# A two-block model kernel with GpSimd's DMA descriptor ring cut to 4 KB and its SBUF space given to three buffer rings

### What does this kernel compute?

```python
def peer_ffn(h, wq, sub_keys, u, v):
    def block(start):                      # 128 tokens
        ...
        top, pos = lax.top_k(cand, PEER_TOPK)
        eid = jnp.take_along_axis(cand_id, pos, axis=-1).reshape(PEER_BLOCK, PEER_HEADS * PEER_TOPK)
        g = jax.nn.softmax(top, axis=-1).reshape(PEER_BLOCK, PEER_HEADS * PEER_TOPK).astype(xb.dtype)
        act = jax.nn.gelu(jnp.einsum('td,ted->te', xb, u[eid]))
        return jnp.einsum('te,ted->td', g * act, v[eid])
```

### What was edited?

GpSimd's DMA descriptors are kept in a ring in SBUF, 16 KB of each partition by default. The change asks for 4 KB. The 12 KB hold one more part in `W` (4 KB), and one more slot in each of `W_hi` and `W_lo` (8 KB). Since the row slots `rows_b` lie over `W_hi` and `W_lo`, they become four, and the ring of rows has nine slots. The buffer `sum_in`, which lies there too in the first block, has four slots in place of three. VectorE still makes the first three parts of `W_lo`, which is what FIRST_LOWS says.

```diff
-RAW_RING, SPLIT_RING = 6, 3
-RING = 8
+RAW_RING, SPLIT_RING = 7, 4
+FIRST_LOWS = 3
+RING = 9
+DMA_SCRATCH = 4096
...
-        rows_b = nc.alloc_sbuf_tensor_at("rows_b", [P, 3, 2 * D], F32, offset=wl_at)
+        rows_b = nc.alloc_sbuf_tensor_at("rows_b", [P, 4, 2 * D], F32, offset=wl_at)
...
-        rows = [rows_a[:, i, :] for i in range(3)] + [rows_b[:, i, :] for i in range(3)] + [rows_c[:, i, :] for i in range(2)]
+        rows = [rows_a[:, i, :] for i in range(3)] + [rows_b[:, i, :] for i in range(4)] + [rows_c[:, i, :] for i in range(2)]
...
-            lows = [SPLIT_RING]
-            po.wait_ge(S_("lo_made"), SPLIT_RING)
+            lows = [FIRST_LOWS]
+            po.wait_ge(S_("lo_made"), FIRST_LOWS)
...
-                    skipped = SPLIT_RING if n == tile_no["z_qk"] else begin
+                    skipped = FIRST_LOWS if n == tile_no["z_qk"] else begin
...
-    nc = bacc.Bacc("TRN2", target_bir_lowering=False, num_devices=1)
+    nc = bacc.Bacc("TRN2", target_bir_lowering=False, num_devices=1, dynamic_dma_scratch_size=DMA_SCRATCH)
```

### Where does the old version spend its time?

The page is one execution under the profiler, slowest core; times in us unless marked ns, Lnnn a source line. Parts: engine busy times, 40 slices in busy tenths (PEclk is TensorE's granted clock), DMA queues, the critical chain, the costliest instruction groups (busy, mean ns, idle before and its releaser), DMA issues.

```text
span 2316.2 us, 25022 instructions
## 1 busy us (share of the span) xinstructions
PE 2031.3 (88%) x8348; PEld 1266.5 (55%) x8348; DVE 1502.3 (65%) x3789; ACT 766.5 (33%) x1771; POOL 926.2 (40%) x688
## 2 busy tenths in 40 slices
PE   7999999999998999997779987869999878777776
PEld 4855589878776555442346554624565546332322
DVE  5777523144324678986777776868876667877655
ACT  2323244344131333333333332233324322333332
POOL 2721368776421333343433333233323332444442
PEclk9999999999999999999989999989999989999999
DMA  8556455555425999999999999999999999999996
GB/s 317 217 190 213 163 184 193 196 197 201 145 101 172 424 422 415 423 388 420 423 419 393 420 422 421 415 413 390 423 388 388 377 420 367 398 416 422 409 425 292
DMA packets 139761, 777.34 MB, mean 336 GB/s; under 512 B 15512, under 2 KB 17688, under 8 KB 73072
## 3 DMA queue, kind: packets, MB, share of 16 engines
q0 software_dynamic: 79248, 559.83, 59.0%
q1 hardware_dynamic: 60240, 215.86, 25.1%
q10 hardware_dynamic: 144, 0.05, 0.0%
HBM read 774.62 MB, written 1.06 MB: 335 GB/s over the span
## 4 chain that ended last, share of the span: by engine, by line
PE 48%; DMA 23%; DVE 22%; ACT 4%; issue 2%; POOL 1%; SPq 0%; DVEq 0%; ACTq 0%; POOLq 0%
PE banks L955 15%; PE banks L844 15%; DMA rows_c<-in_uv,p_eid 10%; PE banks L992 7%; DMA rows_b<-in_uv,p_eid 5%; DMA arena<-in_uv,p_eid 5%; DMA W<-in_weights 3%; PE banks L1201 2%; DVE rows_b L2518 2%; DVE arena L2518 2%; DVE rows_c L2518 2%; DVE arena L2031 2%; PE banks L1431 2%; ACT arena L1628 1%; DVE arena L2287 1%
## 5 line engine op out<-in xcount | busy, mean ns | idle before, releaser
L955 PE MATMUL banks<-arena 128*128 128x512 f32 x712 | 348.5, 627 | 95.7 <-ACT arena L1637 95.6
L791 POOL DMA_INDIRECT arena<-in_uv,p_eid x192 | 221.9, 1156 | 492.4 <-PE banks L955 396.8
L724 POOL TENSOR_TENSOR W_lo<-W,W_hi 128x1024 fp32r<-128x1024 f32 x131 | 324.1, 2483 | 175.9 <-ACT W_hi L1575 126.9
L955 PE MATMUL banks<-rows_b,arena 128*128 128x512 f32 x668 | 326.2, 628 | 55.7 <-ACT arena L1637 55.7
L791 POOL DMA_INDIRECT rows_b<-in_uv,p_eid x192 | 211.3, 1101 | 307.9 <-PE banks L955 235.3
L1626 ACT ACTIVATE arena<-arena 128x2 f32<-128x2 f32 x256 | 52.0, 203 | 842.4 <-DVE arena L2037 841.8
L2518 DVE SCALAR_TENSOR_TENSOR rows_b<-rows_b,H 128x1024 f32<-128x1024 f32 x192 | 232.7, 1224 | 109.1 <-DMA rows_b<-in_uv,p_eid 107.4
L2518 DVE SCALAR_TENSOR_TENSOR arena<-arena,H 128x1024 f32<-128x1024 f32 x192 | 232.9, 1225 | 93.2 <-DMA arena<-in_uv,p_eid 89.7
L955 PEld LDWEIGHTS banks<-arena 128*128 128x128 f32 x712 | 133.9, 198 | 270.6 <-issue 145.2
L955 PE MATMUL banks<-rows_c,arena 128*128 128x512 f32 x460 | 225.0, 632 | 51.7 <-ACT arena L1637 51.5
L955 PEld LDWEIGHTS banks<-rows_b,arena 128*128 128x128 f32 x668 | 129.6, 200 | 229.5 <-issue 146.7
(11 more groups left out here) (315 smaller groups left out, 3059.0 us busy)
## 6 DMA issues: line engine op xcount, KB each, us to landing
W<-in_weights SPq DMA_DIRECT2D x384, 512.0 KB, 6.9
sum_in<-in_sums POOLq DMA_DIRECT2D x24, 512.0 KB, 5.0
gain<-in_rows SPq DMA_DIRECT2D x7, 512.0 KB, 12.5
gain<-in_rows POOLq DMA_DIRECT2D x6, 512.0 KB, 5.2
arena<-in_keys SPq DMA_DIRECT2D x3, 1024.0 KB, 8.8
arena<-in_uv,p_eid POOLq DMA_INDIRECT x192, 11.9
rows_b<-in_uv,p_eid POOLq DMA_INDIRECT x192, 12.4
arena<-in_rows POOLq DMA_DIRECT2D x1, 2048.0 KB, 14.4
```

The source lines that it names most:

```text
L724: po.tensor_tensor(W_lo[:, slot, :], W[:, (PARTS * n + part) % RAW_RING, :], W_hi[:, slot, :].bitcast(F32), ALU.subtract).then_inc(S_("lo_ ...
L791: po.indirect_dma_start(rows[slot], None, io[f"uv{l}"], bass.IndirectOffsetOnAxis(ap=p_eid[:, t, j:j + 1], axis=0))\
L955: mm = pe.matmul(banks[:, plan.bank(f"p_v{c}", b), :], diag[:, m % DIAGS, :], rows[slot][:, D + b * BLK:D + (b + 1) * BLK], start=j == 0, ...
```

### How fast was the old version?

| | value |
|---|---|
| time, median of 3 | 2313.67 us (2312.22 to 2321.39) |
| span of the profiled execution | 2316.2 us |
| TensorE (PE) busy | 2031.3 us, 88% |
| VectorE (DVE) busy | 1502.3 us, 65% |
| ScalarE (ACT) busy | 766.5 us, 33% |
| GpSimd (POOL) busy | 926.2 us, 40% |
| DMA | 777.34 MB, mean 336 GB/s |
| queue of GpSimd (software) | 559.83 MB, 59.0% of 16 engines' span |
| queue of SyncE (hardware) | 215.86 MB, 25.1% of 16 engines' span |

### What was predicted before the run?

TensorE was taken to bound the kernel before the gathers, the DMA engines from 750 us on. Gains of 2 + 7 + 4 = 13 us, of which 11 were taken, gave 2303 us, range 2292 to 2315.

### Faster or slower?

New time over old: 0.9931, so faster.

The changed kernel takes 2295.85 us (median of 4 runs, 2294.94 to 2304.45), the kernel before 2313.45 us beside it; the ratio is 0.9931, 95% interval 0.9909 to 0.9953. Measured a second time, on another chip, it took 2300.49 us against 2314.47 us, ratio 0.9931 again (0.9911 to 0.9951). So the gain is 0.7%, 16 us.

The account below looks back on a forecast made before the run.

Parts of the forecast that it names:

- ahead of the gathers: 300 to 446 us, TensorE-bound: the fourth split slot and the seventh weight part give back about 2 us.
- the bandwidth sets the steady stretch: Near the end, five gathers are in flight; a sixth lands 2.46 us later and moves no byte sooner.
- the seventh weight part behind 750 us: From 750 us on: no gain was claimed for this part, only a share of about 2 us before the gathers.
- the DMA engines are the limit: From 750 us on: DMA engines busy at 1.01, moving 425 GB/s, so most of the 1560 us is untouched.
- the holes: DMA shares 0.81, 0.89, 0.77: the ninth slot covers at most 2.46 us each, about 7.3 us, plus 4 on smaller ones.
- The strongest way to the other side: At the gathers: 4 KB cannot hold their descriptors, GpSimd waits, about 2365 us; chance of slower 0.09.

### Why was the prediction right, and where its sum was not?

**The direction and the range.** A gain of 10.7 us to 2303 us was forecast, with 2292 to 2315 us as the range; the kernel went from 2313.45 to 2295.85 us, 17.6 us faster, and 14.0 us in a repetition. The direction and the range hold. The size was taken too small, and its terms were put in the wrong places: 11 of 13 us to the ninth row slot, and the seventh weight part was given only a share in 2 us. The 11 us were for holes in the DMA engines' work, which closed by about 2 us, while of the 7.5 us of lead ahead of the gathers only 2 stood in the sum, and of the weight part's gain behind them nothing. That the total came out inside the range is in part luck.

**The main cause.** The seventh weight part and the ninth row slot give nearly all of the gain, and each gives more than half of it when it is added alone. Over a kernel with only the short descriptor ring (ratio to the kernel before 1.0015, 1.0002 to 1.0028), a seventh weight part alone gave 0.9963 (0.9942 to 0.9983), 12 us, and a ninth row slot alone 0.997 (0.995 to 0.999), 10 us. Taken out of the changed kernel (0.9931, 0.9911 to 0.9951), the weight part cost 10 us (2307.5 us, ratio 0.9974, 0.9959 to 0.9989) and the row slot about 5 us (2304.45 us, ratio 0.9952, 0.9924 to 0.9979; this last difference lies within the intervals). What the split slot and the sum_in slot give is not resolved: added together beside the seventh part they take the ratio from 0.9963 to 0.9952, 2.5 us, beside the ninth row slot from 0.997 to 0.9974, nothing, but with the sum_in slot alone taken out of the changed kernel it took 2301.38 us (0.9954, 0.9937 to 0.9972), 5 us more. All three differences lie within the intervals.

**What was right: the bandwidth sets the steady stretch.** The prediction said that a ninth gather in flight moves no byte sooner and only lands later, by the 2.46 us of one gather at full rate. The median landing time rose from 11.8 to 12.4 us to 14.2 to 14.4 us, by 1.8 us in one group of slots and 2.5 in another, while full stretches stayed at 425 GB/s. It did not say that this is paid once more at the end: from the last issue to the end of the kernel it is 28.9 to 29.6 us with eight slots (five profiles) and 31.5 to 31.6 us with nine (five profiles).

**Missed term: the seventh weight part behind 750 us.** The step read "the DMA engines are the limit" as if a weight ring could not matter there, since bytes are the same. But weights and gathers share the engines: behind 755 us a part takes a median of 14.6 us from issue to landing, while over the whole kernel the median is 6.9 us, so a ring that covers the latency in the first half does not cover it here. The kernel before already waited 17.2 us for weights there, in 16 places (waits of TensorE's matmuls and of its weight loads added up, which overlap in part), 20.8 us in a second profile, and 33.6 us with only the short descriptor ring. With a ninth row slot and no seventh part the waits were 51.6 and 67.2 us in two kernels, with both 25.9 to 30.6 us in three profiles, with the seventh part and eight row slots 12.6 and 11.9 us. Each such wait holds back the weighted sums that free the row slots. That the waits are shorter and the time is shorter is measured; that the one makes the other is the reading, since no run took these waits away alone.

The Trainium skill, page "DMA: Bandwidth & Descriptors", section "Queues, rings and completion order", says that each DMA engine takes turns between the queue rows it has work for. This case agrees in the medians: one more gather in GpSimd's queue lengthened a gather's landing by 1.8 to 2.5 us, and a weight part's median landing behind 755 us only from 14.6 and 14.9 us to 15.2 us with the ninth row slot alone (15.6 us in the changed kernel with six weight parts). It is different at one place near 1250 us, told below under the holes, where one wait of 8.7 to 8.9 us is the longest of the 51.6 and 67.2 us. What made the other waits for weights grow is not shown by the medians; a part of it may be that TensorE, with rows at hand earlier, comes to the weights earlier. This stays open.

**Missized term: the holes.** Three holes of 4.0, 2.4 and 4.8 us were to shrink by 2.46 us each, 7.3 us, and smaller ones by 4 us. Holes at these places did not go away: where the kernel before had shares of 0.81, 0.89 and 0.77 (at 1560, 1800 and 1940 us), the changed kernel has 0.90, 0.83 and 0.81 in its first profile (at 1540, 1800 and 1940 us). Summed from 760 to 2260 us in stretches of 20 us, what lacks to a share of 1.0 is 18.6 and 17.8 us in the two profiles of before and 17.4 and 15.2 us after: about 2 us closed, not 11. One place works against the rest, and the forecast had nothing for it: the ninth row slot opened a new hole. The kernel before from 1260 to 1280 us (busy us of PE, PEld, DVE, ACT, POOL, then clock, DMA share, GB/s):

```profile
1260.00:1280.00 20.00, 20.00 (x117) 14.10 (x116) 11.40 (x35) 7.24 (x20) 5.31 (x6) 1.00 1.03 409
```

The changed kernel in its second profile, with TensorE's and GpSimd's instruction that ends its longest wait there:

```profile
1260.00:1280.00 20.00, 11.86 (x64) 9.98 (x65) 18.61 (x61) 2.47 (x8) 2.05 (x2) 0.74 0.83 325
...
1268.14 5.94 PE L994 MATMUL banks<-arena,W 128*128 128x128 f32 x32 [8.45 <-DMA W<-in_weights]
...
1276.07 1.12 POOL L793 DMA_INDIRECT rows_b<-in_uv,p_eid  x1 [17.25 <-PE banks L957]
```

SyncE issues a transfer of 1 MB from `bias_scratch`, and weight parts behind it in the same queue, at 1242 to 1258 us. It landed 8.2 to 10.1 us later in the five profiles with eight row slots, and 15.1 to 21.5 us later in the five with nine. With nine, TensorE then waited 4.9 to 8.9 us in one piece for a weight part, with eight never over 1.8 us there. In the profile above the granted clock fell to 0.50 in the course of that wait, and 32 matmuls took 5.94 us where the kernel before took 3.7; GpSimd, whose gathers wait for TensorE to free slots, issued none for 17 us. That stretch alone lacks 3.2 and 3.4 us of the 17.4 and 15.2, so elsewhere about 5 us of holes closed. Why that one transfer lands so late is not shown.

From the first gather to the end the two kernels took 1575.2 and 1576.1 us before and 1572.9 and 1571.5 us after, 3.5 us, though the medians ask for more. Since single executions differ by several us (what lacks is 17.8 to 20.8 us in the five profiles with eight row slots and 11.6 to 19.2 us in the five with nine), the profiles do not divide the gain better than this.

**Missized term: ahead of the gathers.** The prediction gave 2 us, because TensorE is busy for 143.87 of 146 us from 300 to 446 us. That stretch indeed gave nothing: from the matmul that closes the stretch before it (at 236.6 and 229.3 us in the kernel before, 226.2 and 225.5 us in the changed one) to the first gather it is 504.4 us in both profiles of before and 503.5 and 504.4 us in the changed kernel. But it is not the whole first part, and the stages before 240 us were not looked at one by one:

- Up to the first product with a low half of the weights (44.6 us) the raw weights of the modulation are streamed, and TensorE and VectorE waited for them. It came at 44.6, 44.4, 43.8, 45.5 and 44.2 us with six parts, and at 42.2, 42.5, 42.6, 43.5 and 44.6 us with seven: 1.4 us in the mean, though one with seven parts came as late as those with six.
- From there to 135 us, the split products of the first projection, 90.7 and 91.1 us fell to 88.3 and 88.2. With the seventh part alone it was 90.5, with the split slot and six parts 90.1: the two work together. By the code a part in the weight ring is freed only when its low half is made, and that waits for a slot in the split rings.
- Before the gathers VectorE waited 7.2 us for sum_in in the first profile of before, 3.8 us in the second, 0.7 and 0.9 us in the changed kernel, nearly all of it from 135 to 237 us. The diff makes this ring longer as a side effect of the constant; the prediction did not see it. Kernels with three such slots lose 6 to 7 us in this stretch in some executions (two of six profiles), those with four in none of four. In those two TensorE's granted clock was 0.80 and 0.83 from 195 to 215 us, in the eight others 1.00: behind a pause of 2.85 and 2.99 us, in which TensorE waited for the late attention, the clock fell to 0.50 for some 10 and 7 us, the lower of its two levels.

Together the profiles put 7.5 us of lead (mean of two each) ahead of the first gather, in place of 2.

**The strongest way to the other side** was that 4 KB are too few for the descriptors in flight and GpSimd waits, at about 2365 us. With the short ring and nothing else the kernel took 2315.48 us, ratio 1.0015 (1.0002 to 1.0028): a small cost of 0.15% where none was forecast. The 512 gathers' issues took 590.2 us in all (580.0 and 582.4 us before), and GpSimd's idle time ahead of them that no other engine explains 25.6 us (29.0 and 30.1 us before). No wait for room is seen, with nine row slots neither (issues of 593.4 and 590.7 us in the changed kernel, with 28.1 and 27.9 us of such idle time): the ring is long enough. The Trainium skill, page "DMA: Bandwidth & Descriptors", section "The descriptor swizzle", gives 9 read and 9 write descriptors per engine for a transfer of 1 MiB to 128 partitions, and its section "Terms" 16 bytes for one; as an estimate from that page, nine gathers take 9 x 9 x 16 = 1296 bytes of each of an engine's two rings, under a third of 4096. The traces agree in that GpSimd shows no wait for room, with eight or with nine row slots.

### What carries over to other kernels?

A full DMA queue does not make a second ring on the same engines worthless: its latency has grown with the load (here a median of 6.9 us over the whole, 14.6 us in the loaded stretch), so its depth has to be judged by the landing time in that stretch. When a constant sizes several rings, list every buffer that it sizes and price each one in its own stage. And where one gather more is kept in the queue at a bandwidth limit, reckon one gather's time more at the end of the kernel (here 2.3 us), and look at what else on the same DMA engines lands later (here one transfer of 1 MB, by 5 us or more).

### What did the runs show of the hardware that was not expected?

Cutting GpSimd's descriptor ring from 16 KB to 4 KB costs no more than 0.0 to 0.3% (ratio 1.0015, 1.0002 to 1.0028) with eight slots for gathers of 128 rows of 8 KB (about five of them between issue and landing at a time: 12.4 us of landing at 2.46 us a gather), and frees 12 KB of every partition. And the same kernel's executions can differ by 7.3 us (733.7 against 741.0 us to the first gather) where a single transfer of 512 KB is at hand about 3 us later in front of an in-order engine: the pause that this made on TensorE (2.85 us) was followed by about 10 us at a granted clock of 0.50, in which four matmuls took 2.07 us in place of 1.13. One profile on each side would have put this down to the change.
